# Hybrid decoder layer: hi and lo of h side by side, one 512-column product for both

**Profiler page.** One profiled execution on the slowest core, in us unless ns is written; L12 is line 12 of the kernel. 1 busy time (PEld: TensorE's weight loads), 2 busy tenths in 40 slices (PEclk: granted clock), 3 DMA queues, 4 the chain that ended last, 5 costly groups with the idle time before them and its releaser, 6 DMA issues.

```text
span 1803.0 us, 24278 instructions
## 1 busy us (share of the span) xinstructions
PE 1371.2 (76%) x10914; PEld 838.8 (47%) x10914; DVE 532.4 (30%) x690; ACT 371.3 (21%) x422; POOL 37.9 (2%) x34
## 2 busy tenths in 40 slices
PE   7999999999999999997558465574564755756654
PEld 7999998455756778875213122131121211311211
DVE  5555444536346376544002010020010100201102
ACT  5444344333132154444001000010000000100001
POOL 1000000001101110000000000000000000000000
PEclk9999999999999999998878787787786887877877
DMA  9554466331111167564899999999999999999993
GB/s 354 206 184 152 139 232 221 106 105 55 55 54 60 37 231 261 211 256 187 365 425 429 429 424 427 425 428 429 425 430 426 429 427 426 427 430 425 430 424 151
DMA packets 94333, 529.06 MB, mean 293 GB/s; under 512 B 7696, under 2 KB 10010, under 8 KB 64698
## 3 DMA queue, kind: packets, MB, share of 16 engines
q1 hardware_dynamic: 89424, 514.50, 70.4%
q0 software_dynamic: 2192, 9.29, 1.4%
q10 hardware_dynamic: 2650, 4.26, 0.6%
HBM read 521.74 MB, written 6.29 MB: 293 GB/s over the span
## 4 chain that ended last, share of the span: by engine, by line
PE 52%; DMA 39%; DVE 4%; ACT 2%; issue 1%; SPq 1%; ACTq 0%; DVEq 0%; POOL 0%; POOLq 0%
DMA arena<-in_expert_w_up 26%; DMA arena<-in_expert_w_down 13%; PE ps L543 11%; PE ps L884 10%; PE ps L991 8%; PE ps L619 5%; PE ps L601 4%; PE ps L1019 3%; PE ps L774 1%; PE ps L505 1%; PE ps L791 1%; PE ps L588 1%; PE ps L793 1%; DVE arena L1578 1%; PE ps L577 1%
## 5 line engine op out<-in xcount | busy, mean ns | idle before, releaser
L991 PE MATMUL ps<-ring,arena 128*32 128x512 f32 x1024 | 276.0, 701 | 129.8 <-DMA arena<-in_expert_w_up 129.8
L991 PE MATMUL ps<-arena 128*32 128x512 f32 x1024 | 275.9, 700 | 88.4 <-DMA ring<-in_expert_w_gate 88.4
L1019 PE MATMUL ps<-arena 128*32 128x512 f32 x512 | 145.8, 728 | 61.0 <-DMA ring<-in_expert_w_down 61.0
L1019 PE MATMUL ps<-ring,arena 128*32 128x512 f32 x512 | 145.8, 728 | 58.7 <-DMA arena<-in_expert_w_down 58.7
L991 PEld LDWEIGHTS ps<-ring,arena 128*32 128x32 f32 x1024 | 64.1, 126 | 233.4 <-DMA arena<-in_expert_w_up 138.4
L543 PE MATMUL ps<-h_hi,w_hi 128*128 128x256 f32 x544 | 154.8, 285 | 4.4 <-DVE w_lo L1450 4.4
L543 PE MATMUL ps<-h_hi,w_lo 128*128 128x256 f32 x544 | 154.6, 284 | 0.0
L543 PE MATMUL ps<-h_lo,w_hi 128*128 128x256 f32 x544 | 154.6, 284 | 0.0
L991 PEld LDWEIGHTS ps<-arena 128*32 128x32 f32 x1024 | 64.7, 126 | 179.6 <-issue 179.0
L619 PE MATMUL ps<-ring,arena 128*128 128x512 f32 x320 | 147.8, 605 | 0.0
L1850 DVE TENSOR_TENSOR arena<-arena,ps 128x512 f32<-128x512 f32 x64 | 44.0, 687 | 319.0 <-PE ps L1029 319.0
(11 more groups left out here) (297 smaller groups left out, 2046.3 us busy)
## 6 DMA issues: line engine op xcount, KB each, us to landing
ring<-in_w_in SPq DMA_DIRECT2D x34, 2048.0 KB, 7.8
ring<-in_expert_w_up SPq DMA_DIRECT2D x16, 4096.0 KB, 21.0
arena<-in_expert_w_up SPq DMA_DIRECT2D x16, 4096.0 KB, 30.3
arena<-in_expert_w_gate SPq DMA_DIRECT2D x15, 4096.0 KB, 20.6
ring<-in_expert_w_gate SPq DMA_DIRECT2D x15, 4096.0 KB, 29.8
arena<-in_expert_w_down SPq DMA_DIRECT2D x8, 4096.0 KB, 20.0
ring<-in_expert_w_down SPq DMA_DIRECT2D x8, 4096.0 KB, 29.3
ring<-in_expert_w_down SPq DMA_DIRECT2D x16, 2048.0 KB, 20.5
```

Source lines behind the costliest of these rows:

```text
L991: last = mm(ps[32 * j:32 * j + 32, u % 2, :], XS[:, k, 32 * j:32 * j + 32], place(u, j)[:, HID * kk:HID * kk + HID], start=k == 0, stop=k ...
L1019: last = mm(ps[32 * j:32 * j + 32, 2 + nb, :], HIDT[:, kh, 32 * j:32 * j + 32], place(u, j)[:, 2048 * r + 512 * nb:2048 * r + 512 * nb + 512],
```

**Starting point.**

| what | value |
|---|---|
| time, median of 3 | 1804.15 us (1799.27 to 1805.01) |
| the profiled execution | 1804.94 us, span 1803.0 us |
| TensorE matmul busy | 1371.2 us (76%) |
| VectorE busy | 532.4 us (30%) |
| ScalarE busy | 371.3 us (21%) |
| HBM traffic | 528 MB, 293 GB/s over the span |
| chain of waits | PE 52%, DMA 39%, DVE 4%, ACT 2% |

**Reference program.**

```python
h = rms_norm(x, attn_norm_w)                    # (1, 256, 2048), float32
proj = jnp.einsum('btd,dc->btc', h, w_in)
q, k, v, z, gates = _split(proj, (1024, 256, 256, 3 * 1024 + 288, 2 * 2048))
# q, k, v: sliding-window attention (window 128, 16 heads on 4 key heads)
# z: token shift with shift_mix, then RWKV-7 (r, k, v; 288 low-rank columns: decay, a, gate)
x = x + (sigmoid(gA) * (A @ W_A) + sigmoid(gB) * (B @ W_B)) @ w_out
x = x + hierarchical_moe(rms_norm(x, ffn_norm_w))   # 32 experts of 512, each at most 32 tokens here
out = rms_norm(x, final_norm_w)
```

**Patch.** The two halves of h are laid out in one tensor, `[k, hi/lo, token]`, so that `both(k)` is 512 contiguous columns. For each block one product of w_hi takes all 512 columns into the whole PSUM bank (hi in the first 256, lo in the last 256), and one product of w_lo with h_hi adds 256 columns to the first half: two products for three. ScalarE copies the second half of the bank to SBUF, VectorE adds the first half to it in place, and then multiplies by the row scale from SBUF. v and the gates keep their three products.

```diff
--- before.py
+++ after.py
@@ -169,7 +169,8 @@
             w3 = [over(early, f"w_{x}", [P, 3, 1024]) for x in ("hi", "lo")]
             w1 = [over(early, f"w4_{x}", [P, 1, 1024]) for x in ("hi", "lo")]
             over(early, "below_h", [P, 1024], F32)
-            h_hi, h_lo = (over(early, f"h_{x}", [P, KT, TOK]) for x in ("hi", "lo"))
+            h2 = over(early, "h_both", [P, KT, 2, TOK])
+            h_hi, h_lo = (h2[:, :, x, :] for x in range(2))
         with ExitStack() as late:
             m_hi, m_lo = (over(late, f"m_{x}", [P, KT, TOK]) for x in ("hi", "lo"))
             over(late, "below_n", [P, 4096], F32)
@@ -261,6 +262,10 @@
 
         def hf(x, k, t0=0, n=TOK):
             return (h_hi, h_lo)[x][:, k, t0:t0 + n]
+
+        def both(k):
+
+            return h2[:, k, :, :].rearrange("p x t -> p (x t)")
 
         def late_pieces(b):
 
@@ -539,9 +544,8 @@
 
                 hi, lo = pieces(buf)
                 for n, k in enumerate(ks):
-                    for p, (w, x) in enumerate(PRODUCTS):
-                        last = mm(out, (hi, lo)[w][:, 128 * n:128 * n + 128], hf(x, k),
-                                  start=start and n == 0 and p == 0, stop=stop and n == 7 and p == 2)
+                    mm(out, hi[:, 128 * n:128 * n + 128], both(k), start=start and n == 0, stop=False)
+                    last = mm(out[:, 0:TOK], lo[:, 128 * n:128 * n + 128], hf(0, k), start=False, stop=stop and n == 7)
                 return last
 
 
@@ -554,7 +558,7 @@
                     if x in (0, 4):
                         pe.wait_ge(S("h_lo_done"), 4 + x)
                     pe.wait_ge(S("w_lo"), i * 16 + (x + 1))
-                    unit(x % 4, ps[:, 4 * b + c, 0:TOK], range(8 * h, 8 * h + 8), h == 0, h == 1)\
+                    unit(x % 4, ps[:, 4 * b + c, :], range(8 * h, 8 * h + 8), h == 0, h == 1)\
                         .then_inc(S("w_used"), 1)
             for x in range(UQ):
                 c = x % 4
@@ -567,7 +571,7 @@
                 pe.wait_ge(S("w_lo"), UZ + x + 1)
                 buf = q_buffer(x)[0]
                 if b < 2 or c < 2:
-                    last = unit(buf, ps[:, 4 * (b % 2) + c, 0:TOK], range(8 * h, 8 * h + 8), h == 0, h == 1)
+                    last = unit(buf, ps[:, 4 * (b % 2) + c, :], range(8 * h, 8 * h + 8), h == 0, h == 1)
                 else:
 
                     for k in range(4):
@@ -583,10 +587,11 @@
                 h, t = divmod(y, 3)
                 m = (128, 128, 32)[t]
                 pe.wait_ge(S("w_lo"), UZ + UQ + y + 1)
+                hi, lo = pieces(q_buffer(UQ + y)[0])
                 for k in range(8):
-                    for p, (w, v) in enumerate(PRODUCTS):
-                        last = mm(ps[0:m, 4 + t, 0:TOK], pieces(q_buffer(UQ + y)[0])[w][:, m * k:m * k + m], hf(v, 8 * h + k),
-                                  start=h == 0 and k == 0 and p == 0, stop=h == 1 and k == 7 and p == 2)
+                    mm(ps[0:m, 4 + t, :], hi[:, m * k:m * k + m], both(8 * h + k), start=h == 0 and k == 0, stop=False)
+                    last = mm(ps[0:m, 4 + t, 0:TOK], lo[:, m * k:m * k + m], hf(0, 8 * h + k),
+                              start=False, stop=h == 1 and k == 7)
                 last.then_inc(S("w_used"), 1)
 
             for y in range(UG):
@@ -1107,8 +1112,19 @@
             act.wait_ge(S("ms_done"), 1)
             f(rstd[:, 2:4], rstd[:, 2:4], ACT.Sqrt).then_inc(S("rt_done"), 1)
             act.wait_ge(S("ss_done"), 2)
+            def z_rest(e, i):
+                c = 4 * (e // 8) + e % 4
+                act.wait_ge(S("z_done"), i * 8 + (c + 1))
+                act.wait_ge(S("w_used"), i * 16 + (4 + e + 1))
+                f(zs[:, c % 4, :], ps[:, c, TOK:2 * TOK], ACT.Copy).then_inc(S("z_rest"), 1)
+
+            def qk_rest(c):
+                act.wait_ge(S("w_used"), 4 + UZ + (8 * (c // 4) + 4 + c % 4 if c < 8 else 16 + 4 + c - 8) + 1)
+                f(qT[:, c, :] if c < 8 else kTa[:, c - 8, :], ps[:, c % 8, TOK:2 * TOK], ACT.Copy).then_inc(S("qk_rest"), 1)
+
             def z_out(e, i):
                 c = 4 * (e // 8) + e % 4
+                z_rest(e, i)
                 act.wait_ge(S("zs_done"), i * 8 + (5 + c + 1))
                 f(zT[:, bass.ds(i * 8 + c, 1), :].rearrange("p a t -> p (a t)"), zs[:, c % 4, :], ACT.Copy,
                   scale=omm[:, bass.ds(i * 8 + 3 + c, 1)]).then_inc(S("za_done"), 1)
@@ -1141,6 +1157,9 @@
                     z_out(x - LAG, 2)
             def lora_out(t):
                 m = (128, 128, 32)[t]
+                act.wait_ge(S("z_done"), 4 + 24)
+                act.wait_ge(S("w_used"), 4 + UZ + UQ + 3 + t + 1)
+                f(zs[0:m, t, :], ps[0:m, 4 + t, TOK:2 * TOK], ACT.Copy).then_inc(S("z_rest"), 1)
                 act.wait_ge(S("zs_done"), 5 + 24 + t + 1)
                 f(lz[0:m, t, :], zs[0:m, t, :], ACT.Copy, scale=omm[0:m, t:t + 1]).then_inc(S("za_done"), 1)
 
@@ -1174,6 +1193,8 @@
                 e = x - LAG
                 if x < LAG:
                     z_out(16 - LAG + x, 2)
+                elif e < UQ and e % 8 >= 4 and e < 22:
+                    qk_rest(4 * (e // 8) + e % 4)
                 elif e == UQ - 1:
                     act.wait_ge(S("w_used"), 4 + UZ + UQ)
                     for t in range(TT):
@@ -1182,10 +1203,10 @@
                     lora_out(e - UQ - 3)
                 elif e >= UQ + UL and (e - UQ - UL) % 8 == 7:
                     if e == UQ + UL + 7:
-                        act.wait_ge(S("z_done"), 27)
+                        act.wait_ge(S("z_done"), 4 + 27)
                     gate_out()
                     gate_out()
-            act.wait_ge(S("z_done"), 27)
+            act.wait_ge(S("z_done"), 4 + 27)
             f(lz[0:64, 0, :], lz[0:64, 0, :], ACT.Tanh).then_inc(S("lora_done"), 1)
             f(lz[:, 1, :], lz[:, 1, :], ACT.Sigmoid).then_inc(S("lora_done"), 1)
             f(lz[0:32, 2, :], lz[0:32, 2, :], ACT.Sigmoid).then_inc(S("lora_done"), 1)
@@ -1423,11 +1444,17 @@
             dve.wait_ge(S("pro_dve"), 5)
 
             dve.sem_inc(S("zs_done"), 5)
+            dve.sem_inc(S("z_done"), 4)
             dve.sem_inc(S("w_used"), 4)
+            def z_add(e, i):
+                c = 4 * (e // 8) + e % 4
+                dve.wait_ge(S("z_rest"), i * 8 + (c + 1))
+                v.tensor_tensor(zs[:, c % 4, :], ps[:, c, 0:TOK], zs[:, c % 4, :], ALU.add).then_inc(S("z_sum"), 1)
+
             def z_mul(e, i):
                 c = 4 * (e // 8) + e % 4
-                dve.wait_ge(S("w_used"), i * 16 + (4 + e + 1))
-                v.tensor_tensor(zs[:, c % 4, :], ps[:, c, 0:TOK], rbc[:, :], ALU.mult).then_inc(S("zs_done"), 1)
+                dve.wait_ge(S("z_sum"), i * 8 + (c + 1))
+                v.tensor_tensor(zs[:, c % 4, :], zs[:, c % 4, :], rbc[:, :], ALU.mult).then_inc(S("zs_done"), 1)
 
             def z_mix(e, i):
                 c = 4 * (e // 8) + e % 4
@@ -1439,9 +1466,11 @@
 
             def z_out(x, i):
                 if (x - LAG) % 8 >= 4:
-                    z_mul(x - LAG, i)
+                    z_add(x - LAG, i)
                 if (x - LAG - 1) % 8 >= 4:
                     z_mix(x - LAG - 1, i)
+                if (x - LAG) % 8 >= 4:
+                    z_mul(x - LAG, i)
 
             def z_lo(x, i):
                 n, src = z_piece(x)
@@ -1471,17 +1500,22 @@
                 z_out(x, 2)
 
             def qk_out(c):
-                dve.wait_ge(S("w_used"), 4 + UZ + (8 * (c // 4) + 4 + c % 4 if c < 8 else 16 + 4 + c - 8) + 1)
+                o = qT[:, c, :] if c < 8 else kTa[:, c - 8, :]
+                dve.wait_ge(S("qk_rest"), c + 1)
+                v.tensor_tensor(o, ps[:, c % 8, 0:TOK], o, ALU.add).then_inc(S("qk_sum"), 1)
+                dve.wait_ge(S("qk_sum"), c + 1)
                 if c < 8:
-                    v.scalar_tensor_tensor(out=qT[:, c, :], in0=ps[:, c, 0:TOK], scalar=HD ** -0.5, in1=rbc[:, :],
+                    v.scalar_tensor_tensor(out=o, in0=o, scalar=HD ** -0.5, in1=rbc[:, :],
                                            op0=ALU.mult, op1=ALU.mult).then_inc(S("qk_done"), 1)
                 else:
-                    v.tensor_tensor(kTa[:, c - 8, :], ps[:, c - 8, 0:TOK], rbc[:, :], ALU.mult).then_inc(S("qk_done"), 1)
+                    v.tensor_tensor(o, o, rbc[:, :], ALU.mult).then_inc(S("qk_done"), 1)
 
             def lora_mul(t):
                 m = (128, 128, 32)[t]
-                dve.wait_ge(S("w_used"), 4 + UZ + UQ + 3 + t + 1)
-                v.tensor_tensor(zs[0:m, t, :], ps[0:m, 4 + t, 0:TOK], rbc[0:m, :], ALU.mult).then_inc(S("zs_done"), 1)
+                dve.wait_ge(S("z_rest"), 24 + t + 1)
+                v.tensor_tensor(zs[0:m, t, :], ps[0:m, 4 + t, 0:TOK], zs[0:m, t, :], ALU.add).then_inc(S("z_sum"), 1)
+                dve.wait_ge(S("z_sum"), 24 + t + 1)
+                v.tensor_tensor(zs[0:m, t, :], zs[0:m, t, :], rbc[0:m, :], ALU.mult).then_inc(S("zs_done"), 1)
 
             def lora_mix(t):
```

(2 more changed lines are left out.)

**Forecast.** The prediction took TensorE alone to bound the projections: 7.9 us saved by merged products less 1 us of stalls gives 6.9 us less, so 1797.3 us, range 1792 to 1804.

**Effect.** New time over old: 0.9961, so close to no change.

The changed kernel takes 1797.01 us (median of 20 runs, 1792.19 to 1803.92) against 1804.0 us for the kernel before (20 runs): ratio 0.9961, 95% interval 0.995 to 0.9972, so 5 to 9 us less. Timed again on another occasion it took 1798.97 us (12 runs), ratio 0.997 (0.9955 to 0.9986).

What follows compares the result with a forecast made beforehand.

Steps and rivals of the forecast that it cites:

- What bounds the stage: Projections, from 20.7 us to the first gate product: TensorE alone is the chain; VectorE and ScalarE wait for it.
- What a merged product saves: In z, q, k and the low-rank part: about 13 ns for each of 592 merges, 7.9 us less in all.
- The ring of VectorE and ScalarE: Loop of z: add and mix lengthen it from 3.22 to about 4.0 us against a 2.77 us unit; 1 us stall.
- the buffered weights: Loop of z: three units (8.3 us) less 4.4 us almost exactly hold four lags of 1.2 us; up to 0.3 us stall per group.

**Why the prediction was right in its sum and wrong in two of its steps.**

The prediction said 1797.3 us, 6.9 us under the kernel before, and 1797.01 us was measured, 7.0 under. That the totals agree so closely is luck: 4.0 us of its saving did not come, 1 us of its cost did not come either, and over 2 us came from a place that it did not have.

- **What bounds the stage: right.** It held that TensorE alone sets the length of the projections. From the first unit to the gate products the stage went from 226.1 to 223.3 us, with no wait of TensorE in it, and with the new evictions but the old three products the kernel took 1804.93 us against 1804.63 us (ratio 1.0003, 0.9994 to 1.0012).
- **What a merged product saves: wrong by half.** It took from the kernel before that a product costs its columns plus 13 ns, whatever its neighbours: 120 ns for 256 columns in a stream of such, 227 ns for 512 in a stream of such, so 347 ns for a pair against 360 for three, 13.3 ns less. Where the two alternate in z, q and k, both profiles of the changed kernel show 353.3 ns a pair: 6.7 ns less, times 592 pairs is 3.9 us instead of 7.9. The stage bears this out: it was 2.9 us shorter, with 1.1 us more lost to the lower clock at its start. A cost read from a uniform stream was carried to a mixed one. Why the mixed one runs slower is open. With the 512-column products of a unit put first and the 256-column ones behind, a pair took 350 ns, which points to the switch; but the alternating stream itself can run at 346.7 ns. It did so in a stretch of the low-rank part of the changed kernel, and, with 160 idle semaphore increments put ahead of the projections, for nearly all of z, q and k in the one execution traced.
- **The ring of VectorE and ScalarE, which wait for each other from one split of weights to the next: its period right, its price wrong.** It put the period at 4.0 us per unit of eight blocks, in the four units of eight that carry an eviction; it measured 3.94. It charged 1 us of waits for TensorE; there was none. Its own count left the buffered weights just short; the unit turned out 2.83 us long and not 2.77, which gives the ring some 0.06 us more each, and TensorE found every piece ready. Nor did it need that: in the execution with the increments, whose units took 2.77 us, TensorE waited for no piece either.
- **What it left out: where the code lies.** With 3.9 us from the products and nothing for the evictions, the time should have been 1800 us. The rest comes in RWKV, which the change doesn't touch. TensorE's program lost 672 instructions ahead of it, and TensorE's unexplained waits there (put down to "issue") fell from 5.1 to 2.0 us (3.6 in a second trace). That the position is the cause of the waits' change was shown by moving it alone: with 48 tiny transposes (96 instructions) put into the kernel before, in a wait of TensorE, where they cost no time, those waits fell to 2.94 us and the time to 1800.96 us against 1804.63 (ratio 0.9984, 0.9971 to 0.9997). Three programs at the old position (to a multiple of 256 instructions) had 5.13, 4.77 and 4.99 us of such waits, at the same four places in the code; five traces at the new one had 2.00, 3.61, 2.45, 2.56 and 2.94, on average 2.7, again at places common to them. That is 2.25 us between the averages.

So the main cause of the measured gain is twofold: 3.9 us from the merged products (592 pairs at about 353.3 ns instead of 360), and by the traces about 2 us, by the time of the shifted kernel 0.5 to 5 us, from the code's new position. Together about 6 us, or up to 7.6 us by the medians (3.9 + 3.7), against 5 to 9 us measured in one comparison and 2.5 to 8 us in the other. How much of the second part belongs to this change is luck of position: another edit ahead of RWKV may take it back.

That the waits are loads of code rests on three things: they follow the position in the program, not the work; the step of 256 instructions, taken from the Trainium skill, "Runtime: NRT & Kernel Launch", section "Instruction fetch mechanics", put back the old pattern of waits in the changed kernel (160 increments) and made the new one in the kernel before (96 increments, or 48 transposes); and all 24 waits of TensorE over 0.3 us in RWKV, in eight traces, began 0.2 to 2.0 us after the start of a packet of the instruction queue, 19 of them 1.1 to 1.8 us after (the packets take 0.9 to 1.7 us; in the kernel before one began at 454.6 us, and the wait of 1.99 us at 454.9). As such packets often come 3 to 5 us apart there, this supports the reading and does not prove it. A shift of another size was not tried, so the exact rule stays open.

**What to carry to other kernels.**

When products are merged, price the merged stream in its own mixture: what the streams of equal products gave here, 346.7 ns a pair, was only the best that the alternating one reached, and most of it took 353.3. Added evictions may run slower than the unit for four units in eight and still cost nothing, if the buffers between hold it and the next four catch up. And where a change of TensorE's program moves an untouched stage of short products by a microsecond or two, look at the waits put down to issue, with the engine that each of them stands before, and shift the code alone before giving the credit to the idea.

**What the runs showed of the hardware.**

- A product of 256 columns behind a weight load took 120.0 ns and one of 512 took 226.7 ns, both at 2.4 GHz: 13.3 ns over columns / 2.4 GHz. The Trainium skill, "TensorE: Matmul & The Clock Gate", section "Back-to-back issue gap", gives 2.5 ns over it for a product alone, and about 131 ns a product for a stream with weight loads at 512 columns. The trace shows neither for these fp32r products; what is measured here decides.
- Alternating products of 512 and 256 columns, with weights of 128 columns at full clock, have two rhythms, 353.3 and 346.7 ns a pair. In z, q and k two traces kept to the first throughout. A third, of a program with 160 semaphore increments ahead, kept to the second for most of the 528 pairs ahead of v and took the first behind v. In the low-rank part all three took the second for most of the first two units and, behind eight pairs with weights of 32 columns, one close to the first. So one program shows both, and where they changed, products of another kind stood between. What chooses the rhythm was not found.
- A semaphore increment in TensorE's program is not free: 160 of them delayed the first unit by 16.3 us and 96 by 6.3 us. With 80 at its start TensorE began its first product at 13.17 us, so each took about 0.17 us, by estimate. 48 transposes of 16 x 16 took 1.45 us.
- TensorE's waits in RWKV keep their places when the code keeps its position, and their lengths vary: at the four places of the old position 1.99, 1.15, 1.31 and 0.68 us in the kernel before, 1.99, 1.17, 0.93 and 0.68 us with the new evictions alone, and 1.69, 0.85, 1.23 and 1.22 us with the 160 increments; at two places of the new one 0.79 and 0.98 us, and 1.55 and 1.50 us, in the same kernel.
